# First block's down projections: the first column waits per inner tile instead of once ahead

### Which function is being tuned?

```python
D_FF = 2816                                # 22 inner tiles of 128
def conv_mlp(h, w_up, conv_w, conv_b, w_down):
    S = h.shape[1]
    u = h @ w_up                           # (512, 5632): gate and value halves
    up = jnp.pad(u, ((0, 0), (CONV_WIDTH - 1, 0), (0, 0)))
    uc = conv_b + sum(conv_w[j] * up[:, j:j + S] for j in range(CONV_WIDTH))
    gate, val = jnp.split(uc, 2, axis=-1)
    return (jax.nn.gelu(gate, approximate=True) * val) @ w_down
```

### What does the change do?

The wait for all 22 inner tiles goes from the end of `up_pairs`. `down` takes its first two columns out of the loop, which keeps three trips; in the first column `multiply` gets a `per_tile` function, so that TensorE waits for `ff_ready` ahead of each inner tile's three matmuls, one count further each time. The other seven columns wait for no inner tile.

```diff
             def down(T):
-                with loop(pe, 4, [(hi, 6), (lo, 6), (ev, 2)]):
-                    for a in range(2):
-                        s = next_slot()
-                        for j in range(3):
-                            n = min(KT, FT - KT * j)
-                            multiply([([(k, fh, fl, KT * j + k) for k in range(n)], s, T)], j == 0, j == 2)
+
+                def column(first=False):
+                    s = next_slot()
+                    for j in range(3):
+                        n = min(KT, FT - KT * j)
+                        part_ready = (lambda: pe.wait_ge(ff_ready, ffr.up())) if first else None
+                        multiply([([(k, fh, fl, KT * j + k) for k in range(n)], s, T)], j == 0, j == 2, part_ready)
+
+                column(True)
+                column()
+                with loop(pe, 3, [(hi, 6), (lo, 6), (ev, 2)]):
+                    column()
+                    column()
...
                 with loop(pe, FT - 1, [(hi, 2), (lo, 2), (ev, 2)]):
                     for _ in range(2):
                         project(T)
-                pe.wait_ge(ff_ready, ffr.up(FT))
```

### Where does the old version spend its time?

The page is one execution under the profiler, slowest core; times in us unless marked ns, Lnnn a source line. Parts: engine busy times, 40 slices in busy tenths (PEclk is TensorE's granted clock), DMA queues, the critical chain, the costliest instruction groups (busy, mean ns, idle before and its releaser), DMA issues. The chain is left out here.

```text
span 4058.8 us, 64401 instructions
## 1 busy us (share of the span) xinstructions
PE 3729.9 (92%) x24514; PEld 3367.8 (83%) x24514; DVE 2584.4 (64%) x3535; ACT 1478.7 (36%) x2467; POOL 912.6 (22%) x812
## 2 busy tenths in 40 slices
PE   7988999798799969999999889998999999898998
PEld 5766877476587859998998889998999899797998
DVE  5757753566776367864446466877677444647677
ACT  2533332253333233434233333444344312434334
POOL 1123110212311043320002032324232000305232
PEclk9998999799899979999999999999999999999999
DMA  3111223111122213222110222322222211022223
GB/s 108 46 63 62 93 88 103 64 48 58 62 93 88 101 54 104 99 94 81 53 58 17 68 76 94 105 89 81 97 100 94 76 47 63 12 78 73 95 99 104
DMA packets 125013, 313.66 MB, mean 77 GB/s; under 512 B 48768, under 2 KB 48896, under 8 KB 124512
## 3 DMA queue, kind: packets, MB, share of 16 engines
q1 hardware_dynamic: 124064, 304.65, 22.7%
q0 software_dynamic: 704, 5.63, 0.4%
HBM read 307.99 MB, written 2.10 MB: 76 GB/s over the span
## 5 line engine op out<-in xcount | busy, mean ns | idle before, releaser
L2444 PE MATMUL acc<-x_hi,w_hi 128*128 128x264 f32 (+1 forms) x2192 | 636.2, 342 | 140.4 <-DVE x_lo L1313 89.8
L630 ACT CAST w_hi<-stage 128x1024 fp32r<-128x1024 f32 x312 | 325.8, 1046 | 1063.0 <-PE acc L2444 871.1
L2444 PE MATMUL acc<-x_lo,w_hi 128*128 128x264 f32 (+1 forms) x2192 | 622.6, 336 | 0.0
L2444 PE MATMUL acc<-x_hi,w_lo 128*128 128x264 f32 (+1 forms) x2192 | 620.3, 335 | 0.0
L1285 DVE TENSOR_TENSOR w_lo<-stage,w_hi 128x1024 fp32r<-128x1024 f32 x312 | 448.4, 1437 | 221.1 <-ACT w_hi L630 213.6
L2444 PEld LDWEIGHTS acc<-x_hi,w_hi 128*128 128x128 f32 x2192 | 383.8, 197 | 214.3 <-issue 102.0
L1713 DVE TENSOR_TENSOR w_lo<-stage,w_hi 128x512 fp32r<-128x512 f32 (+1 forms) x432 | 419.3, 972 | 135.0 <-ACT w_hi L928 126.8
L2444 PEld LDWEIGHTS acc<-x_hi,w_lo 128*128 128x128 f32 x2192 | 383.6, 197 | 36.5
L2444 PEld LDWEIGHTS acc<-x_lo,w_hi 128*128 128x128 f32 x2192 | 383.7, 197 | 35.4 <-issue 1.0
L928 ACT CAST w_hi<-stage 128x512 fp32r<-128x512 f32 (+1 forms) x432 | 260.2, 602 | 405.6 <-PE acc L2891 297.2
L1713 DVE TENSOR_TENSOR w_lo<-s_blocks,w_hi 128x512 fp32r<-128x512 f32 x320 | 270.6, 860 | 40.3 <-ACT w_hi L928 38.9
(11 more groups left out here) (398 smaller groups left out, 8691.9 us busy)
## 6 DMA issues: line engine op xcount, KB each, us to landing
stage<-weights SPq DMA_DIRECT2D x568, 512.0 KB, 3.3
rotary_decay<-tables POOLq DMA_DIRECT2D x2, 2048.0 KB, 8.6
x<-x_in SPq DMA_DIRECT2D x1, 2048.0 KB, 8.4
lse_rows<-lse_columns SPq DMA_DIRECT2D x128, 0.5 KB, 2.0
max_rows<-max_columns SPq DMA_DIRECT2D x128, 0.5 KB, 2.0
out<-x SPq DMA_DIRECT2D x8, 256.0 KB, 2.1
rotary_masks<-tables SPq DMA_DIRECT2D x2, 784.0 KB, 4.4
consts<-consts POOLq DMA_DIRECT2D x2, 529.0 KB, 3.8
```

Source lines behind the costliest of these rows:

```text
L630: nc.scalar.copy(whi[p][:, :], stage[p][:, :]).then_inc(hi_ready, 1)
L2444: ins = mm(ps[:, b, 0:tn], ww, act_[:, kt, t0:t0 + tn], start=start and n == 0 and q == 0, stop=stop and n == last and q == 2)
```

### How fast was the old version?

| | |
|---|---|
| median of three runs | 4051.22 us (4050.56 to 4054.8) |
| profiled execution, its own time | 4060.69 us |
| its span in the profile | 4058.8 us |
| TensorE matmul busy | 3729.9 us, 92% |
| VectorE / ScalarE / GpSimd busy | 64% / 36% / 22% |
| granted TensorE clock, mean | 0.958 |
| granted clock in 1290 to 1296.7, 1305.1 to 1308, 1308 to 1310, 1311 to 1312 us | 1.00, 0.50, 0.50, 1.00 |

### Did it help?

About level: a run takes 0.28% less time than it did.

The changed kernel takes 4038.71 us (median of 7 runs, 4033.93 to 4046.59), the kernel before beside it 4050.56 us (7 runs, 4047.46 to 4054.8): a ratio of 0.9972, 95% interval 0.9961 to 0.9984, or 11 us (6 to 16). The forecast was 20 us, to 4031 us, within 4025 to 4038; the median lies 0.7 us above that range.

What follows compares the result with a forecast made beforehand. TensorE was taken to set the pace at the seams; 8.22 + 8.29 us of idle time plus 2.5 + 1.6 us of half clock gave 20.6 us, less a few tenths, so 4031 us, range 4025 to 4038.

Steps and rivals of the forecast that it cites:

- The idle time at the seams goes, with no new wait: Between up and down matmuls, TensorE's idle 8.22 us in layer 0 and 8.29 us in layer 1 go.
- The half clock goes with it: First down strip after the gap: clock stays up, returning 2.5 us in layer 1 and 1.6 us in layer 0.
- The 44 added waits cost nothing where they stand: First down columns: the per-tile waits are long satisfied when TensorE reaches them, as in the second block, 0.0 us idle.
- The rival in which each wait drains the matmul pipeline: Down phase: each of 44 waits costs some 0.4 plus 0.2 us, 26 us in all, near 4057 us; slower: chance 0.01.
- The gain should arrive whole: Behind the down phase: everything hangs on its end, so 20.6 us, less a few tenths for signal latencies, reaches the kernel time.
- later stretches at half clock: After the seams: these may shift the time by a microsecond or two either way.

Runs made afterwards that it cites:

- a second set of runs: The changed kernel, unedited, timed once more against the kernel before: 4037.17 us, ratio 0.9965 (0.9953 to 0.9977), 14 us gained.

### Why was the prediction right at the seams and wrong for the kernel?

The cause of the measured outcome is in two parts. The waits for the last inner tile left TensorE's path, and the two feed-forwards became 9.4 and 10.8 us shorter. Of these 20.2 us the timed runs show 11 (6 to 16; 14 in a second set of runs). Against the gain, writing two columns out ahead of the loop moved all later TensorE instructions, and the second block's attention sections came out about 5 us longer on average over ten traces: 30 satisfied wait instructions added to the kernel before, with the loop and the seams as they were, moved its later instructions by as much against the instruction packets and made it 5 us slower (ratio 1.0012, 1.0001 to 1.0023, only just clear of no change).

**The idle time at the seams goes, with no new wait: right.** It was 8.22 and 8.29 us; the changed kernel has none, and the first down matmul follows the last up matmul after 0.23 us. With the waits per tile in layer 0 alone, or in layer 1 alone, only that layer's feed-forward was shorter, by 9.7 or 9.6 us.

**The half clock goes with it: right, a little oversized.** The first down strip took 7.16 and 8.12 us, partly at a granted clock of 0.50, 1.2 GHz, after TensorE had been idle for 8 us. It now takes 5.79 us, and a window across the seam has 1.00, 2.4 GHz. That returns 1.4 and 2.3 us, 3.7 in all, where the forecast had 4.1 from strips of 5.58 us. The Trainium skill, page "TensorE: Matmul & The Clock Gate", Part 1, says the array's clock is gated according to how busy TensorE has lately been; the trace agrees, with 0.50 behind the gap and 1.00 once it is gone.

**The 44 added waits cost nothing where they stand: right.** The second strip, with eight of them, takes 5.58 us (1299.58 - 1294.00), as a strip without them did. The rival in which each wait drains the matmul pipeline, for a time of 4057 us, fell with that.

**"The gain should arrive whole": wrong.** This is the step that failed. The forecast took everything behind the down phases to keep its length, and put the added instructions at nothing. A pair of columns written out in each layer is 542 more TensorE instructions (42,367 against 41,825), and the instruction queue carried 170 packets in place of 168. Those packets are 16 KB; the 542 instructions are two packets and 30 instructions, an estimate by the count of 256 to a packet on the page named below. So at the matmuls looked at in the second block the packets come some 2 to 6 us earlier than they did, measured from the matmul that waits, and some now come while small transfers bring the rows of softmax maxima that TensorE waits for. At one matmul the wait grew from 0.3 to 1.6 to 2.2 us, at another from 0.3 to about 1.1, at a third from 1.6 to 2.6 to 3.1; at two others, where a packet now comes ahead of those transfers, it shrank, from 1.0 to 1.4 down to 0.35 and from about 1.0 to 0.35. At these five matmuls all ten traces sort by the place of the instructions, whatever else was changed. With 226 waits added to the changed kernel, which brings the place back, the five waits came back to their old lengths, and the gain in time was 18 us (13 to 23) instead of the 11 (6 to 16) and 14 (9 to 19) of the two sets of runs without them, though these intervals overlap.

The Trainium skill, page "Runtime: NRT & Kernel Launch", section "Instruction fetch mechanics", says that an engine's instructions are refilled in 16 KiB blocks of 256 by a DMA queue of their own, and that the cost of crossing a block is "mostly hidden". The trace agrees on the block: 2.75 MB in 168 packets, and two more, 33 KB, for 542 instructions. On the cost this case has an exception: where a block meets small transfers on the path, 0.6 to 1.9 us each time.

**What stays open.** With the feed-forwards left out, the ten traces, aligned matmul by matmul and cut into 20 stretches, differ by the place of the instructions in the two attention sections alone: 3.4 and 1.7 us longer on average at the new place, and under 1 us either way in every other stretch. Of these 5 us the waits for the rows explain about 2 net (all of them are 10.3 to 12.9 us in the four traces with the old place, 12.1 to 14.3 us in the six others). Part of the rest is half clock behind a longer wait: in the second layer the clock fell there in five of six traces and in none at the old place, and where it did not, with the 30 waits, that section took 91.3 us in spite of the longer wait. In the first layer part of it can't come from these waits: in five of the six traces, and in one of the four at the old place (95.5 us), the clock stood at 0.50 for 6.8 to 13.7 us around the section's start, ahead of the waits that grew, against 3.4 in the others; why is not shown. By time, a kernel that waits per tile inside the loop of four trips, so that no column is written out and no later instruction moves, gained no more than the changed kernel beside it (4036.71 and 4037.17 us); and with the columns written out but the one wait for all tiles put back, the kernel took 3 us more than before (-2 to 8). So that the place of the packets lengthens these waits is shown; that it is the whole of the 6 to 9 us missing (20.2 less the 14 and 11 timed) is not.

**The range was too narrow, and the base too sure.** The three runs of the kernel before lay within 4.3 us; 28 others ranged from 4045 to 4063 us. The forecast let later stretches at half clock shift by a microsecond or two. Two traces of the kernel before differ by 10 us in span, and one stretch of some 150 us in the second block took 144.0 to 145.5 us in seven of the ten traces, with 3.4 to 6.8 us of TensorE's busy time at half clock, and 150.1 or 150.2 us in the three others, with 17.1, at the old place and the new alike.

### What carries over to other kernels?

Writing a loop's trip out is a change to everything behind it: count the instructions it adds and look for stretches that wait for small transfers, since an instruction packet landing among them cost 0.6 to 1.9 us each time here. To tell such an effect from the change itself, move the instructions alone, with a few satisfied waits in idle time, and compare the same waits in both traces. And price a gain from the stretch where it arises, but let timed runs of the whole kernel, not one span against another, say how much of it arrives.

### What did the runs show of the hardware?

Thirty satisfied wait instructions, standing in idle time, made a kernel of 4 ms about 5 us slower (0.4 to 9), though the stretches that hold them grew no longer. One instruction packet of 16 KB, which itself took 0.9 to 1.4 us, coming among the 1,216 4-byte packets of a row, lengthened TensorE's wait for the row by 0.6 to 1.9 us; the longest 4-byte packet took 25 to 33 ns instead of 9 in all but one of the 26 such cases, and at the matmul with the largest effect the last nine of them began only as the instruction packet ended. Waits per tile that are satisfied cost TensorE nothing that shows: a strip of 24 matmuls with eight of them took the same 5.58 us as one without.
